# Attention in steps that take both score maps, with convolution and modulation matmuls placed between them

### Which function is being tuned?

```python
for i in range(3):                       # sandwich RMSNorm + adaLN around each
    u = rmsnorm(x, ln_pre[i]) * (1 + sc) + sh
    f = swiglu(u, up, down) if i != 1 else mixer(u)
    x = x + (0.5 if i != 1 else 1.0) * gt * rmsnorm(f, ln_post[i])

def mixer(u):                            # D = 1024
    q, k, v, bg, cg, xc = split(u @ w_in)              # six groups of 512 columns
    s = einsum(q, k) * 64 ** -0.5                      # 4 heads x 2 maps of width 64
    p = softmax(s); pd = p[map 0] - lam * p[map 1]     # differential attention
    o = rmsnorm(pd @ v, subln_g) * (1 - lambda_init)
    conv = bg * short_conv(cg * xc, conv_w)            # 3 taps along the tokens
    return concat([o, conv]) @ w_o
```

### What was edited?

The number of matmul columns is the same. What changes is how attention is cut and what stands between its steps.

- A **step** takes both maps of one key chunk: two S (L645 of the new file) into a pair of banks (0, 1 or 2, 3, by the step's parity), one exponential over 1024 columns (L969) where the mask is one for all 512 queries, or two of 2x256 columns (L975) where it is not (4 chunks of 12), then eight PV (L657) into banks 4, 5 and 6, three accumulators of 129 columns to a bank. 96 large steps and 8 small ones (L966) replace 192 and 16 iterations. TensorE runs one step ahead, not two iterations.
- There is one set of accumulators, so the first PV of a unit waits for VectorE's copies (L1254: 387, 387 and 258 columns, or 387 and 129 in a small unit) of the unit before it.
- The small units stand between the large ones: block 0 and the 256 block of each head in turn, then the four units of block 1. After the last one, only block 1 of the last head is still to be closed; its turn stands behind group 5 of `out_proj` (1).
- Convolution parts 0 and 1 run as before. The 18 units of parts 2 and 3 go to bank 7, one unit after another, between S(n+1) and PV(n) of the steps: 3, 3 and 2 matmuls in three steps (4 and 4 in two for a block of 256), then a step without. ScalarE copies all three types out (L949, behind the exponential of the step that ends the unit); the product (L1209) and the middle tap (L1213) are VectorE's. The four modulation pieces and the turns (L665) use the same bank, and each use waits for the one before it to be copied out.
- The exponential's buffers, the accumulator copies and the convolution's buffers move in SBUF.

The plan of who stands where is built once, from the step numbers:

```diff
+        aunits = [(b, h) for h in range(4) for b in (0, 2)] + [(1, h) for h in range(4)]
...
+        for un, (b, h) in enumerate(aunits):
+            n0 = ends[un] + (0 if un == LAST else 7 if b == 2 else 2)
+            close_at[n0] = un
+            anorm_at[n0 + 5] = un
+            norm_at[n0 + 6] = un
+            turn_due[un] = n0 + 8
+        cvparts = {512: PARTS[0], 256: PARTS[1]}
...
+        while todo or mods or wait_turns:
+            if wait_turns and turn_due[wait_turns[0]] <= n:
+                un = wait_turns.pop(0)
+                turn_at[n] = un
+                n += 2
+            elif todo:
+                u_, k0 = todo.pop(0), 0
+                for p in cvparts[NB[u_ % 3]]:
+                    task_at[n] = ("conv", u_, k0, k0 + p)
+                    k0 += p
+                    n += 1
+                cv_end[n - 1] = u_
+                n += 1
```

TensorE (`pe_prog`):

```diff
+                for n in range(NT2):
+                    if n + 1 < NS:
+                        emit_s(n + 1)
+                    if n in task_at:
...
+                            if k0 == 0:
+                                bank7_free()
+                            conv_part(i, k0, k1)
...
+                    if n in turn_at:
+                        bank7_free()
+                        turn(turn_at[n])
+                        bank7[:] = [DV, ("mixa", turn_at[n])]
+                    if n < NS:
+                        pv(n)
```

The first PV of a unit (`pv`), and the wide exponential (`exp_step`):

```diff
+                    if ci == 0 and i % 3 == 0 and un > 0 and i // 3 < (3 if aunits[un - 1][0] < 2 else 2):
+                        e.wait_ge(DV.sem, DV["oc", un - 1, i // 3])
...
+                elif len(bcols) == 1:
+                    ex = e.activation(out=PT[:, n % 3, :], in_=ps[:, 1024 * (n % 2):1024 * (n % 2) + 1024], func=AF.Exp,
+                                      bias=biasAll[:, bcols[0]:bcols[0] + 1], scale=0.125)
```

ScalarE (`act_prog`) and the order of VectorE (`dve_prog`) within a step:

```diff
+                for n in range(NT2):
+                    if n < NS:
+                        exp_step(n)
+                    if n in cv_end:
+                        conv_evac(cv_end[n])
+                    if n in anorm_at:
+                        norm(anorm_at[n])
...
+                    if n < NS and ends[steps[n][0]] == n:
+                        o_copy(steps[n][0], n)
+                    if n in close_at:
+                        close(close_at[n])
+                    if n in norm_at:
+                        norm(norm_at[n])
+                    if n in turn_at:
+                        turn_copy(turn_at[n])
+                    if todo and n not in close_at:
+                        what, j, b = todo.pop(0)
```

More of the change, by code:

```diff
@@ new lines, in _build @@
+        todo = list(range(9 * NJ0, 36))
+        mods = [0, 1, 2, 3]
+        while todo or mods or wait_turns:
[11 more added lines that the diff above has]
+                n += 1
+            elif mods and not (wait_turns and turn_due[wait_turns[0]] <= n + 4):
+                for i in mods:
+                    task_at[n] = ("mod", i, 0, 0)
+                    n += 1
+                mods = []
+                n += 1
+            else:
+                n += 1
@@ L569, in conv @@
                 unit = 0
-                for j in range(4):
+                for j in range(NJ0):
                     need_piece("wc", j)
@@ new lines, in emit_s @@
+            def emit_s(n):
+                un, b, h, ci, nch, kc0, vt, bcols = steps[n]
+                if n >= 2:
+                    e.wait_ge(AC.sem, AC["exp", n - 2])
+                for m in range(2):
+                    dst = bank(2 * (n % 2) + m, NB[b])
+                    lo, hi = BLK[b]
+                    mm = e.matmul(dst, lhsT=KT[:, h, kc0:kc0 + 128], rhs=QT[m][:, h, lo:hi], start=True, stop=True,
+                                  skip_group_check=True)
+                mm.then_inc(MM.sem, MM("s", n))
@@ new lines, in pv @@
+            def pv(n):
+                un, b, h, ci, nch, kc0, vt, bcols = steps[n]
+                nt = NB[b] // 128
+                e.wait_ge(AC.sem, AC["exp", n])
+                for i in range(2 * nt):
+                    m, t_ = i // nt, i % nt
+                    if ci == 0 and i % 3 == 0 and un > 0 and i // 3 < (3 if aunits[un - 1][0] < 2 else 2):
+                        e.wait_ge(DV.sem, DV["oc", un - 1, i // 3])
+                    mm = e.matmul(bank(4 + i // 3, 129, 129 * (i % 3)), lhsT=PT[:, n % 3, NB[b] * m + 128 * t_:NB[b] * m + 128 * t_ + 128],
+                                  rhs=Vaug[:, vt, h, 0:129], start=(ci == 0 and i % 3 == 0), stop=(ci == nch - 1),
+                                  skip_group_check=True)
+                mm.then_inc(MM.sem, MM("pv", n))
@@ L599, in turn @@
+            def turn(un):
                 e.wait_ge(DV.sem, DV["on", un])
-                if prev is not None:
-                    e.wait_ge(DV.sem, DV["mixa", prev])
-                for t in range(nt):
-                    mm = e.matmul(bank(6, 128, 128 * t), lhsT=on_t[:, t, :], rhs=ident[:], start=True, stop=True,
+                for t_ in range(NB[aunits[un][0]] // 128):
+                    mm = e.matmul(bank(7, 128, 128 * t_), lhsT=on_t[:, t_, :], rhs=ident[:], start=True, stop=True,
@@ L1097, in conv @@
[L1097 to L1107 removed]
+                    taps_left(j)
@@ new lines, in o_copy, with turn_copy @@
+            def o_copy(un, n):
+                b = aunits[un][0]
+                O = (OcA if b < 2 else OcB).rearrange("p m t e -> p (m t e)")
+                total = 129 * 2 * (NB[b] // 128)
+                e.wait_ge(MM.sem, MM["pv", n])
+                for i in range((total + 386) // 387):
+                    w = min(387, total - 387 * i)
+                    e.tensor_copy(out=O[:, 387 * i:387 * i + w], in_=bank(4 + i, w)).then_inc(DV.sem, DV("oc", un, i))
+            def turn_copy(un):
+                b, h = aunits[un]
+                e.wait_ge(MM.sem, MM["turn", un])
+                e.tensor_copy(out=mixB[b][:, h, :], in_=bank(7, NB[b])).then_inc(DV.sem, DV("mixa", un))
```

302 lines of the change are left out of this document (164 added, 138 removed).

### What did one profiled run look like?

The page is one execution under the profiler, slowest core; times in us unless marked ns, Lnnn a source line. Parts: engine busy times, 40 slices in busy tenths (PEclk is TensorE's granted clock), DMA queues, the critical chain, the costliest instruction groups (busy, mean ns, idle before and its releaser), DMA issues.

```text
span 1053.3 us, 16638 instructions; the slowest of 8 cores (1048.8 to 1053.3 us)
## 1 busy us (share of the span) xinstructions
PE 907.8 (86%) x5638; PEld 484.4 (46%) x5732; DVE 345.6 (33%) x645; ACT 460.3 (44%) x944; POOL 74.5 (7%) x96
## 2 busy tenths in 40 slices
PE   1258999999999998779988888488999999999995
PEld 0123655555544653345544444244436555554455
DVE  2013322122103446735534443715552222210306
ACT  3116411111125556653399999348662111112332
POOL 1100000000000034440000000000000000000000
PEclk8588999999999989979999999689999999999998
DMA  9990286974801194154420000091206660542103
GB/s 171 167 212 25 38 133 111 154 127 77 145 1 40 32 161 119 70 109 72 81 41 2 2 2 2 1 153 33 56 1 110 101 110 14 97 73 38 51 31 120
DMA packets 21825, 81.18 MB, mean 77 GB/s; under 512 B 4336, under 2 KB 7792, under 8 KB 14960
## 3 DMA queue, kind: packets, MB, share of 16 engines
q0 software_dynamic: 11136, 62.98, 36.1%
q1 hardware_dynamic: 10608, 17.13, 4.8%
HBM read 132.60 MB, written 10.49 MB: 136 GB/s over the span
## 4 chain that ended last, share of the span: by engine, by line
PE 66%; ACT 13%; issue 7%; DMA 7%; DVE 5%; ACTq 0%; another core or an unknown queue 0%; DVEq 0%; POOL 0%; SPq 0%; POOLq 0%
PE ps L463 19%; PE ps L418 15%; PE ps L426 15%; ACT R L897 7%; PE ps L584 5%; DMA xTs<-xT 4%; DMA ring<-up 3%; PE ps L530 2%; PE ps L632 2%; ACT R L700 2%; DVE SC L969 1%; PE ps L551 1%; PE ps L382 1%; PE ps L399 1%; PE ps L594 1%
## 5 line engine op out<-in xcount | busy, mean ns | idle before, releaser
L463 PE MATMUL ps<-R,ring 128*128 128x512 bf16 (+1 forms) x1233 | 237.6, 346 | 2.1 <-DVE acoef L926 1.3
L418 PE MATMUL ps<-R,ring 128*128 128x512 bf16 (+1 forms) x1026 | 215.2, 347 | 14.1 <-ACT R L700 6.6
L426 PE MATMUL ps<-R,ring 128*128 128x512 bf16 (+1 forms) x1046 | 213.2, 346 | 0.5
L709 ACT ACTIVATE SC<-ps 128x512 f32<-128x512 f32 (+1 forms) x132 | 69.3, 525 | 278.6 <-PE ps L418 270.3
L976 DVE TENSOR_TENSOR R<-ps,SC 128x512 bf16<-128x512 f32 (+1 forms) x132 | 79.5, 602 | 295.4 <-PE ps L426 258.9
L463 PEld LDWEIGHTS ps<-R,ring 128*128 128x128 bf16 x1248 | 122.8, 99 | 106.1 <-issue 3.3
L418 PEld LDWEIGHTS ps<-R,ring 128*128 128x128 bf16 x1056 | 103.3, 99 | 103.8 <-issue 21.7
L426 PEld LDWEIGHTS ps<-R,ring 128*128 128x128 bf16 x1056 | 103.9, 99 | 88.9 <-issue 3.8
L897 ACT ACTIVATE R<-ps,small 128x256 bf16<-128x256 f32 (+1 forms) x336 | 137.9, 629 | 1.2 <-DVE SC L1089 0.6
L632 PE MATMUL ps<-R 128*128 128x129 bf16 x800 | 80.2, 221 | 37.8 <-ACT R L897 25.7
L738 ACT ACTIVATE SC<-ps 128x512 bf16<-128x512 f32 (+1 forms) x72 | 37.8, 526 | 143.7 <-PE ps L463 119.4
(11 more groups left out here) (105 smaller groups left out, 540.6 us busy)
## 6 DMA issues: line engine op xcount, KB each, us to landing
ring<-up POOLq DMA_DIRECT2D x22, 1024.0 KB, 16.2
ring<-wmod POOLq DMA_DIRECT2D x18, 1024.0 KB, 12.7
ring<-dn POOLq DMA_DIRECT2D x8, 1408.0 KB, 13.2
yT<-xTs SPq DMA_DIRECT2D x16, 256.0 KB, 2.0
ring<-wc POOLq DMA_DIRECT2D x4, 768.0 KB, 18.3
vout<-R SPq DMA_DIRECT2D x10, 256.0 KB, 2.0
xTs<-xT SPq DMA_DIRECT2D x8, 256.0 KB, 6.7
xTs<-xT SPq DMA_DIRECT2D x2, 1024.0 KB, 26.4
```

The source lines that it names most:

```text
L418: mm = e.matmul(bank(q % 3, NB[b]), lhsT=w[:, k, 128 * mm_:128 * mm_ + 128], rhs=uB[b][:, k, :], start=(k == 0), stop=(k == 7))
L426: mm = e.matmul(bank(3 + q % 3, NB[b]), lhsT=w[:, k, 256 + 128 * mm_:256 + 128 * mm_ + 128], rhs=uB[b][:, k, :], start=(k == 0), stop=(k = ...
L463: mm = e.matmul(bank(g % 3, NB[b]), lhsT=w[:, k, col:col + 128], rhs=rhs[b][:, k, :], start=(k == 0), stop=(k == nk - 1))
L709: e.activation(out=sil[:, q % 2, 0:NB[b]], in_=bank(q % 3, NB[b]), func=AF.Silu).then_inc(AC.sem, AC("silu", s, q))
```

### What were the times without the change?

| | |
|---|---|
| median of 3 runs | 1057.24 us (1055.8 to 1077.03) |
| the profiled execution | 1055.77 us, span of its slowest core (core 4) 1053.3 us |
| busy share of that span | PE 86%, ACT 44%, DVE 33%, POOL 7% |
| chain that ended last | PE 66%, ACT 13%, issue 7%, DMA 7%, DVE 5% |

### What was predicted before the run?

ScalarE bounded attention, TensorE the convolution. Steps 152.5, VectorE 13.0 and first step 0.3 end the stage at 663.5; 7.5 more gives 671.0 against 694.26, saving 23.3, less 1 for the clock: 1055.8 becomes 1033.5, forecast 1034, range 1020 to 1046.

### What happened to the run time?

The kernel now needs 2.4% less time.

The kernel after takes 1031.52 us (median of 4 runs, 1028.22 to 1033.11), the kernel before, beside it, 1056.78. The ratio is 0.976, 95% interval 0.9727 to 0.9793. In a second batch it took 1029.02, ratio 0.9745 [0.9723, 0.9767]. All ratios here are to the kernel before, run on the same chip, and leave disturbed runs out.

The account below looks back on a forecast made before the run.

Parts of the forecast that it names:

- The step prices: New attention stage: time of each kind of step from PV to PV, 152.5 us in all for 104 steps.
- The plain step's loop: Steps without convolution: the two pairs of S banks bound them, 2.47 us for two steps, not ScalarE's 1.01 each.
- The wide exponential: ScalarE in attention: one more exponential of 1024 columns over two banks adds 1.01 us, at worst 1.16.
- Rival D: Wide exponential saves nothing: 64 x 0.15 us on ScalarE, 5 us more in time, inside the range; no chance given.
- what VectorE adds: Seams of the attention stage: waits for VectorE's copies, `close`, taps and turns, and late roots, 13.0 us in all.
- The middle tap: VectorE's convolution tap of 1280 columns, taken as 1.4 us, bounds 1.0 and 1.5.
- the product: VectorE's convolution product of 1280 columns, taken as 1.5 us.
- Rival A: Seams of the attention stage: VectorE is never late, 13 us less, 1020 us; chance 0.17.
- Rival B: TensorE's hand-overs between S, convolution and PV cost 0.1 us more at 104 steps, 10 us, 1044; chance 0.21.
- Rival C: Attention stage: stop and go keeps TensorE at 1.2 GHz, 75 us more if always, 1084 at two thirds; chance 0.04.
- The end: Seam to `out_proj` (1): first sum of squares 7.5 us after the stage's end, TensorE idle for 4 of it.
- the clock behind it: After TensorE's idle time at `out_proj` (1): a possible drop to the 1.2 GHz level, taken as 1 us.

Follow-up runs that it names:

- the control: The kernel after, unchanged, run once more with the first batch of experiments: 1029.02 us, ratio 0.9745 to the kernel before.
- copy_later: The kernel after with ScalarE's copy of a finished convolution unit one step later, behind the next exponential: ratio 0.9661 to the kernel before.
- wide_split: The kernel after with each exponential of 1024 columns as two of 512, one for each bank: ratio 0.9802 to the kernel before.
- all_parts: copy_bank7_mods with a convolution unit of 512 columns in four steps of two matmuls, not 3, 3 and 2: 1014.73 us, ratio 0.9604.
- no_interleave: The kernel after with all four convolution parts ahead of attention, only turns and modulation between the steps: ratio 0.9784 to the kernel before.
- bank7_first: The kernel after with VectorE copying a turn out ahead of the next `close`, and a large unit's `close` one step later: ratio 0.9722.
- copy_bank7_mods: The kernel after with the edits of copy_later and bank7_first, and the four modulation pieces behind the last PV: 1014.29 us, ratio 0.9606.

### Why was the prediction right, and where it missed?

**The time.** Forecast 1034, measured 1031.5 and 1029.0: inside the range, 3 to 5 us too long. One term of the sum was 5 us too large; in the first profile a stall that nobody foresaw hid that, so that the profile came closer to the forecast than the sum deserved. In the control, where nothing hides it, the stage from the end of the convolution to the end of the last PV takes 161.4 us, predicted 165.8, and the last PV ends at 655.3 to 659.4, predicted 663.5.

**The step prices held.** With three matmuls 1.54 predicted, 1.53 measured; two, or four of 256, 1.32 and 1.32; behind a copy 2.15 and 2.06 to 2.21; behind one of 256 1.94 and 1.85; with a modulation piece 1.78 and 1.69; plain with one exponential 1.23 and 1.23 in the mean, as pairs of 1.00 to 1.11 and 1.35 to 1.45. The plain steps with an exponential in two parts are the exception: 1.31 predicted, and steps 96 to 98 take 1.60, 1.28 and 1.32, 1.40 in the mean. That an exponential waits behind the copy was a reading of ScalarE's row in the order; copy_later shows it.

**The plain step's loop.** That the two pairs of S banks bound it, not ScalarE, wide_split bears out: 64 x 0.15 more on ScalarE made the steps only 3.5 us longer, and a plain pair 0.15, where two exponentials bound by ScalarE would have made it 0.30.

**The wide exponential.** Taken as 1.01, it adds 1.00. Rival D is out.

**The term that missed: what VectorE adds.** Predicted 13.0 us. For the 102 measured steps the prices sum to 149.4 (the 152.5 without steps 0 and 1, 1.54 each), the measured times to 157.3: 7.9. Of the 5.1 too many, 2.9 are at the three places with late waits (step 25 to 30 9.6 where 11.1 was predicted, 67 to 75 14.4 for 15.4, 39 to 45 9.3 for 9.7). The middle tap, taken as 1.4 from the 0.69 us that a TENSOR_TENSOR and a TENSOR_REDUCE take for 512 columns, takes 0.88, below the lower bound of 1.0 that I had given; the product was right (1.5 and 1.48). That is half a microsecond at each of the first two places; how their other 1.5 us are shared is not worked out. The price of one kind of instruction does not hold for another: of those that read a single tensor, the TENSOR_SCALAR of the tap takes 0.69 ns a column, the TENSOR_REDUCE of 512 columns 1.34. About 0.8 are at unit ends: the first PV waits only for bank 4's copy, and the others follow their own. The rest is hundredths in plain, copy and modulation steps. The mechanism and the places were right, step 30 (1.83 us) and step 75 above all. Rival A, no waits at all, is out.

**Hand-overs.** Rival B wanted 0.1 more at each step. The PV stand 0.057 apart (504.93 to the S at 505.39 for eight) and a full step is 1.53: out. The Trainium skill (TensorE: Matmul & The Clock Gate, Back-to-back issue gap) gives about 81 ns per matmul of 128 columns in a stream of weight loads and matmuls. The groups of eight do not agree here either, with 57 ns at 129 columns.

**The clock inside the stage** stays at 1.00 on all eight cores of the control with TensorE at work for three quarters of it; the 0.98 of core 7's long stretch in the first profile is all in the 6.8 us at half clock. Rival C is out. (Its prices for a part of the work were shares of the 75 us that all of it would cost; TensorE's idle 45 us would have taken up the first of it.) The Trainium skill (same page, A second HAM failure mode: psum-queue depth-cycling) tells of a clock that swings between its levels where matmul groups cycle through PSUM banks with short idle times. The trace does not agree for this stage: 1.00. What does take the clock down here are single waits: 2.0 and 3.4 us by the stall, 3.6 at `out_proj` (1).

**The end.** From the last PV to the first sum of squares 7.05, predicted 7.5; idle 3.6, predicted 4. For the clock behind it I took 1 us. The second sum of squares comes 3.1 to 3.8 us after the first, not 1.9, and the whole rest of the kernel takes 360.7 us in the mean of the cores, not 359.4 as in before: 1.3. In the control it is 361.2, 1.9 more than before, which takes back some of what the VectorE term had too much.

**What was not foreseen** is the stall in step 86. It made the slowest core 5.6 us longer in the profiled execution of the kernel after and covered what the VectorE term had too much. Whether the timed runs had it, their times do not tell.

**What the prediction did not ask.** It priced each step as the order had it, and rightly; but 10.3 of its 78.6 + 27.5 us for convolution steps were one instruction at the wrong place in ScalarE's row.

### What carries over to other kernels?

When an engine serves two chains, the work with slack (here a copy that nobody needs for a step) goes behind the work that is waited for; one line moved gave 10 us of 1030, more than twice what laying the convolution between the steps had brought. Look for the same in each engine's row: an earlier turn's copy on VectorE, with `close` a step later, gave 3.6 more. And price a seam's instructions by rows of the same kind of instruction: the tap, priced by another kind, was half a microsecond out each time. Last, read from the row which wait a long step holds before you mend it: step 26 was taken for one of bank 7, and the edit for bank 7 left it as it was.

### What did the runs show of the hardware?

- TensorE can stop in the middle of a row of short matmuls with no semaphore to wait for: 128 matmuls of two columns, each with its weight load, 0.026 us apart, stopped for 2.0 to 3.4 us on 4 of 48 cores, those on which a 16 KB packet of instructions started late, and for 1.2 to 1.9 on 6 of 32 cores behind the last PV. That TensorE had run out of instructions there fits this, but no run shows it directly.
- The same wait does not always have the same effect on the clock. Step 75 of copy_later takes 4.01 us on all eight cores; on one, core 5, the next two steps ran slow (2.33 and 2.19 us, not 1.53 and 1.32). The 2.5 us wait of all_parts took it down on all eight. The 3.6 us wait at `out_proj` (1) is followed by half clock on all 16 cores of the kernel after and its control, but by none on 8 of the 24 of wide_split, no_interleave and bank7_first, where the second sum of squares comes 1.94 us after the first.
- A busy TensorE can lose its clock too: 0.63 on core 0 of copy_bank7_mods, behind 3.6 us of two-column matmuls without a gap. Behind the pieces after the last PV, with or without a stop in them, half clock follows on 30 of 32 cores.
